# Top-256 of 1024 scores: 32 rounds of max-and-replace on VectorE, against a search for the threshold's bits on ScalarE and GpSimd

## The chip, the cores and the metric

The kernel runs on the 8 cores of one Trainium2 chip. A core has a TensorE for matrix products, a VectorE (DVE) and a ScalarE (ACT) for elementwise work, a GpSimd (POOL) and a SyncE (SP) that issues the transfers. The time is that of the device for the slowest core, in microseconds. The program is the same on all cores. Core c owns 128 of the 1024 tokens and computes what its own tokens need of the earlier ones again by itself; no data passes between cores.

## The reference

One layer of a streaming encoder: a joint projection of the normalized tokens feeds three mixers (sparse attention, sliding-window attention, a state-space scan with a short convolution), whose outputs are gated, merged and projected; cross-attention and a gated feed-forward follow. The change is in the sparse attention, where each of 128 queries takes the 256 best of up to 1024 keys:

```python
score = jnp.einsum('bqhs,bqh->bqs', jax.nn.relu(jnp.einsum('bqhd,bsd->bqhs', iqb, ik)), iwb)
score = jnp.where(admissible[None], score, -jnp.inf)
_, idx = lax.top_k(score, top_k)          # top_k = 256, ties go to the lower index
```

All arithmetic is fp32 in the reference.

## The kernel before

A core keeps its queries on the 128 partitions and the 1024 keys along the free axis, so the scores are one tile `sc` of 128x1024 floats.

**Weights.** 200 chunks of 512 KB stream through a ring of 7 buffers (`wraw`). Every chunk is split into two fp32r parts: ScalarE copies it into `wH` (L1113), and then VectorE (L1512, by `rest_chunks`) or GpSimd (L564) subtracts to get `wL`. There are 5 slots for split chunks. The list `on_pool` says which engine makes `wL`: GpSimd has the chunks of the convolution's inputs (one chunk of 1024x128 each, 12 of them) and every third of the others as far as gate5 and swa0. TensorE waits for `wL` (`lo_ready`) and does three matmuls for each product, `hi*hi + hi*lo + lo*hi`. Every engine runs its instructions strictly in the order in which they are written, so a split that is written behind other work of VectorE comes after that work.

**Order of the program around the change.**
1. Index scores: TensorE makes 8 heads, ScalarE takes the relu, VectorE adds them into `sc` (L1627). The first two convolution products (`conv_c`) are interleaved.
2. Convolution stage, steps t = 0 to 11: TensorE makes product t (`conv_in`, L756 to L758, 48 matmuls, from t = 2 on), ScalarE the first tap (L1215), VectorE three more taps (`taps`, L1668) and for the x channels `weigh_x` (L1680), ScalarE the SiLU. Product t+2 takes the PSUM banks that the taps of t have left. Behind each step's taps VectorE does the splits of `rest_past(...)` and then `top_rounds(n)`.
3. Projections z0, z1, sq0, sq1, gate2, gate3 of 4 chunks each, with VectorE's splits and small preparations between them. TensorE takes a chunk as soon as its split is there.
4. Sliding attention (8 steps) with the chunks of gate0 and gate1 in between.
5. Sparse attention (16 heads) with the chunks of gate4, gate5 and swa0 in between. It needs `sc` as a mask of 0 and -1e30.

**The top-k.** A round is MAX8 (L1652), which finds the 8 largest of each row, and MATCH_REPLACE8 (L1648), which overwrites them with -3e38. The 32 rounds are spread: three behind the taps of each of t = 1 to 9, one at t = 10, one each in sq0 and sq1, the rest in the sliding attention. In the end L1778 turns "overwritten" into the mask.

**GpSimd.** Besides its splits it runs a few blocks by name, each ahead of a given chunk (`besides`). `memory_rest` splits both halves of the normalized memory (`mL`, L539) ahead of gate5's first chunk. Each half waits until ScalarE has written `mH`, which ScalarE does at the end of its steps u = 2 and u = 4 of the sparse attention.

## Time and profile before

| | |
|---|---|
| median of 3 runs | 662.36 us (662.05 to 731.95) |
| profiled execution, its own time | 662.37 us |
| its span on the slowest core | 660.6 us (the cores: 654.5 to 660.6) |
| TensorE busy | 603.0 us (91%) |
| VectorE busy | 512.5 us (78%) |
| ScalarE busy | 374.4 us (57%) |
| GpSimd busy | 94.1 us (14%) |

The span runs from the first to the last instruction of a core; about 1.8 us of the time lies around it. Busy time is an average over stages: TensorE is never idle from 130 to 232 us, and it is idle for most of 8 us before 350 us. Times in the text such as "at 230 us" count from the span's start.

### The profile page before, as it was taken

The page shows a single profiled execution, that of the slowest core. Times are in us where ns is not written, and L with a number is a line of the kernel's source. Part 1 is how long each engine was busy: PE and PEld are TensorE (multiplying, and loading weights), DVE is VectorE, ACT ScalarE, POOL GpSimd, SP SyncE. Part 2 cuts the span into 40 slices and gives each one's busy share as a digit, 9 for nine tenths or more (in the row PEclk, how much of TensorE's full clock was granted, in tenths as well). Part 3 has the DMA queues.
Part 4 walks back from the last instruction along what each step waited for, and adds up shares of the span by engine and source line. Part 5 has one row for each costly group of instructions (what it writes and reads, how often), then busy time and mean ns, then how long its engine had stood idle before and what let it go on. Part 6 is the DMA issues. An engine that isn't in the chain of part 4 may idle for free.

```text
span 660.6 us, 8300 instructions; the slowest of 8 cores (654.5 to 660.6 us)
## 1 busy us (share of the span) xinstructions
PE 603.0 (91%) x3167; PEld 508.5 (77%) x3167; DVE 512.5 (78%) x603; ACT 374.4 (57%) x522; POOL 94.1 (14%) x52
## 2 busy tenths in 40 slices
PE   7989999999999996659878999989989989999996
PEld 7989988888888884449666888778867767788884
DVE  3686779999999778787842575798898848899983
ACT  5765664342222377538662654667575636988881
POOL 2011375112110124212024101000000000000000
PEclk8999999999999999889997999979999999999998
DMA  8853662101101187565304331367989857999960
GB/s 246 286 151 118 184 197 66 64 32 63 35 33 33 62 264 244 151 204 161 96 0 138 118 96 34 118 197 232 325 267 337 285 146 242 336 338 312 338 219 32
DMA packets 31704, 112.29 MB, mean 170 GB/s; under 512 B 3760, under 2 KB 4144, under 8 KB 31664
## 3 DMA queue, kind: packets, MB, share of 16 engines
q1 hardware_dynamic: 31664, 111.76, 53.5%
q8 instruction: 25, 0.41, 0.3%
q14 instruction: 15, 0.12, 0.1%
HBM read 111.22 MB, written 0.52 MB: 169 GB/s over the span
## 4 chain that ended last, share of the span: by engine, by line
PE 76%; DVE 14%; ACT 4%; issue 3%; DMA 2%; POOL 1%; SPq 0%; DVEq 0%; ACTq 0%
PE ps L577 24%; PE ps L602 6%; PE ps L756 6%; PE ps L758 6%; PE ps L757 6%; DVE wL L1512 5%; PE ps L914 4%; PE ps L830 2%; PE ps L832 2%; PE ps L831 2%; DMA kvt<-in_x_win 2%; PE ps L780 2%; PE ps L1084 2%; PE ps L1086 2%; PE ps L1085 2%
## 5 line engine op out<-in xcount | busy, mean ns | idle before, releaser
L1113 ACT ACTIVATE wH<-wraw 128x1024 fp32r<-128x1024 f32 x151 | 156.2, 1054 | 36.5 <-PE ps L577 24.4
L1512 DVE TENSOR_TENSOR wL<-wraw,wH 128x1024 fp32r<-128x1024 f32 x120 | 154.6, 1317 | 18.4 <-ACT wH L1113 15.5
L564 POOL TENSOR_TENSOR wL<-wraw,wH 128x1024 fp32r<-128x1024 f32 x31 | 75.8, 2448 | 227.8 <-ACT wH L1113 227.8
L577 PE MATMUL ps<-wH,a0H 128*128 128x512 f32 x128 | 55.1, 430 | 26.1 <-DVE wL L1512 15.7
L756 PE MATMUL ps<-uH,wH 128*128 128x512 f32 x160 | 64.2, 401 | 0.6 <-DVE sc L1627 0.6
L757 PE MATMUL ps<-uL,wH 128*128 128x512 f32 x160 | 63.2, 395 | 0.0
L758 PE MATMUL ps<-uH,wL 128*128 128x512 f32 x160 | 63.2, 395 | 0.0
L577 PE MATMUL ps<-wH,a1H 128*128 128x512 f32 (+1 forms) x144 | 56.5, 392 | 1.8 <-ACT xv L1442 0.8
L1512 DVE TENSOR_TENSOR wL<-wffn,wH 128x1024 fp32r<-128x1024 f32 x45 | 52.8, 1221 | 5.6 <-ACT wH L1113 4.5
L577 PE MATMUL ps<-wH,a1L 128*128 128x512 f32 (+1 forms) x144 | 55.4, 384 | 0.0
L577 PE MATMUL ps<-wL,a1H 128*128 128x512 f32 (+1 forms) x144 | 55.1, 383 | 0.0
L577 PE MATMUL ps<-wL,a0H 128*128 128x512 f32 x128 | 53.9, 421 | 0.0
L577 PE MATMUL ps<-wH,a0L 128*128 128x512 f32 x128 | 53.2, 416 | 0.0
L577 PEld LDWEIGHTS ps<-wH,a0H 128*128 128x128 f32 x128 | 25.4, 198 | 34.1 <-issue 18.3
L1113 ACT ACTIVATE wH<-wffn 128x1024 fp32r<-128x1024 f32 x45 | 46.5, 1058 | 8.2 <-PE ps L577 4.9
L1668 DVE SCALAR_TENSOR_TENSOR acc<-ps,pcol,acc 128x1023 f32<-128x1023 f32 (+5 forms) x36 | 41.3, 1146 | 6.3 <-ACT acc L1215 5.4
L914 PEld LDWEIGHTS ps<-kvt,pT 128*128 128x128 f32 x256 | 37.8, 193 | 9.6 <-ACT pT L1353 5.8
L1652 DVE MAX8 small<-sc 128x8 f32<-128x1024 f32 x32 | 39.2, 1225 | 0.7
L914 PE MATMUL ps<-kvt,pT 128*128 128x64 f32 x256 | 36.1, 266 | 3.6 <-ACT pT L1353 2.1
L1648 DVE MATCH_REPLACE8 sc<-small,sc 128x1024 f32<-128x1024 f32 x32 | 38.7, 1210 | 0.0
L1346 ACT ACTIVATE tmp<-tmp,small 128x1024 f32<-128x1024 f32 x16 | 19.9, 1241 | 32.5 <-DVE small L1827 32.5
L756 PEld LDWEIGHTS ps<-uH,wH 128*128 128x128 f32 x160 | 30.0, 188 | 8.0 <-DVE sc L1627 1.0
(299 smaller groups left out, 1268.5 us busy)
## 6 DMA issues: line engine op xcount, KB each, us to landing
wraw<-in_wstream SPq DMA_DIRECT2D x151, 512.0 KB, 6.0
wffn<-in_wstream SPq DMA_DIRECT2D x45, 512.0 KB, 12.7
xin<-in_x_win SPq DMA_DIRECT2D x4, 512.0 KB, 9.5
wraw<-in_wstream SPq DMA_DIRECT2D x4, 344.0 KB, 9.8
kvt<-in_x_win SPq DMA_DIRECT2D x2, 512.0 KB, 9.8
sc<-in_x_win SPq DMA_DIRECT2D x2, 512.0 KB, 8.9
xv<-in_mem SPq DMA_DIRECT2D x2, 512.0 KB, 8.7
sc<-in_bar SPq DMA_DIRECT2D x1, 512.0 KB, 4.2
```

The source lines that it names most:

```text
L564: pool.tensor_tensor(lo, src, hi.bitcast(F32), ALU.subtract).then_inc(w_lo_p, 1)
L577: done = mm(*args, **kwargs)
L602: last = turn(dst[:, k * P:(k + 1) * P], src[:, k * P:(k + 1) * P], ident[:, :])
L756: mm(dst, w, uH[:, b0:b1, k, :], start=(k == 0), stop=False)
L757: mm(dst, w, uL[:, b0:b1, k, :], start=False, stop=False)
L758: last = mm(dst, wl, uH[:, b0:b1, k, :], start=False, stop=(k == KT - 1))
L914: ins = mm(ps[:, bank_no(f"dv{half}"), o:o + HD], pT[:, u % 2, b * P:(b + 1) * P], kvt[:, b, HD:2 * HD], start=(b == 0), stop=(b == NB - 1))
L1113: act.activation(hi, src, ACT.Copy).then_inc(w_hi, 1)
L1512: dve.tensor_tensor(lo, src, hi.bitcast(F32), ALU.subtract).then_inc(w_lo_d, 1)
L1648: dve.match_replace(out=sc[:, :], in_to_replace=sm_(M8, 8), in_values=sc[:, :], imm_value=TAKEN).then_inc(tk_rep, 1)
L1652: dve.max(sm_(M8, 8), sc[:, :]).then_inc(tk_max, 1)
L1668: dve.scalar_tensor_tensor(out=acc[:, t % 2, a + back:S], in0=conv_out(t)[:, 0:S - a - back], scalar=col(CW + tap * XC + j), in1=acc[:, t ...
```

## The change

The threshold, which is the 256th largest score of each row, is found bit by bit instead of by rounds.

- **ScalarE counts.** 32 passes of `Sign` over the 1024 scores, each with a running sum (`counted`, L1292 and L1295 of the new file). The first pass compares with 0 and fixes the threshold's sign, and the next 31 each compare with a candidate magnitude. They stand in steps t = 2 to 9, four in each: behind the first tap, behind the chunk's copy, and two behind the SiLU.
- **GpSimd keeps the candidate.** It waits for each pass's sum, decides the bit (TENSOR_SCALAR), adds it in integers (TENSOR_TENSOR) and sets the next candidate (TENSOR_TENSOR, not waited for by ScalarE); all of them are 128x1. 30 memsets of constants are added at the start.
- **VectorE marks.** One count of what lies above the threshold in t = 10 (`above_threshold`), and in t = 11 seven instructions (`taken`): two 128x1, and five of 128x1024 (count, compare, running sum, choose the ties, add). All 32 rounds are gone.
- **Splits.** The 10 chunks of the convolution's products t = 2 to 11 go from GpSimd to VectorE.
- **`memory_rest`** is cut in two: one half ahead of gate5's last chunk, one in swa0.

VectorE (DVE) at the index heads and convolution steps 0 and 1; `sc` are the scores, `acc` the convolution's rows. Before:

```order
L1627 SCALAR_TENSOR_TENSOR sc<-ps,small,sc 128x1024
L1668 SCALAR_TENSOR_TENSOR acc<-ps,pcol,acc 128x255
L1668 SCALAR_TENSOR_TENSOR acc<-ps,pcol,acc 128x254
L1668 SCALAR_TENSOR_TENSOR acc<-ps,pcol,acc 128x253
L1668 SCALAR_TENSOR_TENSOR acc<-ps,pcol,acc 128x255
```

VectorE at the same place, after the change:

```order
L1689 SCALAR_TENSOR_TENSOR sc<-ps,small,sc 128x1024
L1733 SCALAR_TENSOR_TENSOR acc<-ps,pcol,acc 128x255
L1733 SCALAR_TENSOR_TENSOR acc<-ps,pcol,acc 128x254
L1733 SCALAR_TENSOR_TENSOR acc<-ps,pcol,acc 128x253
L1574 TENSOR_TENSOR wL<-wraw,wH 128x1024 x3
L1733 SCALAR_TENSOR_TENSOR acc<-ps,pcol,acc 128x255
```

The three splits behind the taps of step 0 are those of chunks 20, 21 and 22, the inputs of products t = 2, 3 and 4. They were GpSimd's before.

VectorE at convolution step 11 (t = 11), after the change; the L1574 rows at the end are the splits of z1:

```order
L1733 SCALAR_TENSOR_TENSOR acc<-ps,pcol,acc 128x1021
L1745 TENSOR_TENSOR xw<-ps,dts 128x7x128
L1710 TENSOR_TENSOR small<-small 128x1
L1712 TENSOR_SCALAR counted,small<-sc,small 128x1024
L1713 TENSOR_SCALAR sc<-sc,small 128x1024
L1715 SCALAR_TENSOR_TENSOR tmp<-sc 128x1024
L1716 TENSOR_SCALAR small<-small 128x1
L1718 SCALAR_TENSOR_TENSOR sc<-tmp,small,sc 128x1024
L1721 TENSOR_TENSOR sc<-sc,counted 128x1024
L1574 TENSOR_TENSOR wL<-wraw,wH 128x1024 x3
```

Before the change nothing stood between the xw row and the splits.

GpSimd (POOL) from gate4 to dsa0, before (`mL` is the memory's low part, `bar` and `xk` take the scan's inputs):

```order
L539 TENSOR_TENSOR mL<-xkT,mH 128x1024 x2
L564 TENSOR_TENSOR wL<-wraw,wH 128x1024 x2
L543 TENSOR_TENSOR bar<-xin,dts 128x1024
L564 TENSOR_TENSOR wL<-wraw,wH 128x1024
```

and after:

```order
L603 TENSOR_TENSOR wL<-wraw,wH 128x1024 x13
L578 TENSOR_TENSOR mL<-xkT,mH 128x1024
L603 TENSOR_TENSOR wL<-wraw,wH 128x1024
L582 TENSOR_TENSOR bar<-xin,dts 128x1024
L578 TENSOR_TENSOR mL<-xkT,mH 128x1024
L603 TENSOR_TENSOR wL<-wraw,wH 128x1024
```

Gate5's first chunk is now the last of the 13, ahead of both mL.

The diff, cut to its core:

```diff
-    on_pool = [n == P or (c % 3 == 0 and c < tiles["swa1"][0]) for c, (_, _, _, _, n) in enumerate(chunks)]
+    on_pool = [n == P and c < tiles[f"xbc{XBC_ORDER[2]}"][0] or n != P and c % 3 == 0 and c < tiles["swa1"][0] for c, (_, _, _, _, n) in enumerate(chunks)]
...
+            for j in range(TK_PASSES - 2):
+                pool.memset(steps[:, j:j + 1], -2 ** j).then_inc(tk_set, 1)
+            pool.wait_ge(tk_set, TK_PASSES - 2)
...
-            def memory_rest():
-                for m in range(MT):
-                    pool.wait_ge(m_hi, m + 1)
-                    pool.tensor_tensor(flat(mL[:, m, :, :]), mem_g[:, m, :], flat(mH[:, m, :, :]).bitcast(F32), ALU.subtract)\
-                        .then_inc(m_lo, 1)
+            def as_int(c):
+                return sm_(c).bitcast(I32)
+            def threshold():
+                pool.memset(sm_(TMAG), 2.0).then_inc(tk_mag, 1)
+                pool.wait_ge(tk_mag, 1)
+                pool.tensor_tensor(as_int(TREST), as_int(TMAG), steps[:, TK_PASSES - 3:TK_PASSES - 2], ALU.add).then_inc(tk_mag, 1)
+                pool.wait_ge(tk_sum, 1)
+                pool.tensor_scalar(sm_(TSTEP), sm_(TSUM), float(S - 2 * TOPK), None, ALU.is_gt).then_inc(tk_mag, 1)
+                pool.wait_ge(tk_mag, 3)
+                pool.tensor_scalar(sm_(TLIM), sm_(TSTEP), -2.0 * (S - 2 * TOPK) - 1.0, float(S - 2 * TOPK), ALU.mult, ALU.add).then_inc(tk_mag, 1)
+                pool.tensor_scalar(sm_(TOVER), sm_(TSTEP), float(S + 1 - 2 * TOPK), float(TOPK), ALU.mult, ALU.add).then_inc(tk_mag, 1)
+                pool.tensor_scalar(sm_(TNEG), sm_(TSTEP), 2.0, -1.0, ALU.mult, ALU.add).then_inc(tk_mag, 1)
+                pool.tensor_scalar(sm_(TPOS), sm_(TSTEP), -2.0, 1.0, ALU.mult, ALU.add).then_inc(tk_mag, 1)
+                pool.wait_ge(tk_mag, 7)
+                for i in range(1, TK_PASSES):
+                    bit = TK_PASSES - 1 - i
+                    pool.wait_ge(tk_sum, i + 1)
+                    pool.tensor_scalar(as_int(TSTEP), sm_(TSUM), sm_(TLIM), float(2 ** bit), ALU.is_le, ALU.mult).then_inc(tk_mag, 1)
+                    pool.wait_ge(tk_mag, 3 * i + 5)
+                    pool.tensor_tensor(as_int(TMAG), as_int(TREST), as_int(TSTEP), ALU.add).then_inc(tk_mag, 1)
+                    pool.wait_ge(tk_mag, 3 * i + 6)
+                    if bit:
+                        j = max(bit - 2, 0)
+                        pool.tensor_tensor(as_int(TREST), as_int(TMAG), steps[:, j:j + 1], ALU.add).then_inc(tk_mag, 1)
+                pool.wait_ge(tk_val, 1)
+                pool.tensor_scalar(as_int(TSTEP), sm_(TOUT), sm_(TOVER), 1.0, ALU.is_ge, ALU.mult).then_inc(tk_mag, 1)
+                pool.wait_ge(tk_mag, 3 * TK_PASSES + 4)
+                pool.tensor_tensor(as_int(TVAL), as_int(TMAG), as_int(TSTEP), ALU.add).then_inc(tk_mag, 1)
+            def memory_rest(m):
+                pool.wait_ge(m_hi, m + 1)
+                pool.tensor_tensor(flat(mL[:, m, :, :]), mem_g[:, m, :], flat(mH[:, m, :, :]).bitcast(F32), ALU.subtract)\
+                    .then_inc(m_lo, 1)
...
-            besides = {tiles[f"xbc{XBC_ORDER[2]}"][0]: own_norms, tiles[f"xbc{XBC_ORDER[4]}"][0]: own_scaled,
-                       tiles["swa0"][0]: own_x, tiles["dsa0"][0]: own_skip, tiles["gate5"][0]: memory_rest}
+            besides = {tiles[f"xbc{XBC_ORDER[2]}"][0]: own_norms, tiles[f"xbc{XBC_ORDER[4]}"][0]: own_scaled, tiles[f"xbc{XBC_ORDER[4]}"][0] + 1: threshold,
+                       tiles["swa0"][0]: own_x, tiles["dsa0"][0]: own_skip, c_sparse + N_SPLIT + 2: lambda: memory_rest(0), c_sparse + N_SPLIT + 4: lambda: memory_rest(1)}
...
                         .then_inc(bt_cp, 1)
+            passes = [0]
+            def count_passes(n):
+                for _ in range(n):
+                    i = passes[0]
+                    if i == TK_PASSES:
+                        return
+                    passes[0] += 1
+                    if i == 0:
+                        act.wait_ge(ix_acc, IDX_HEADS + 1)
+                        act.activation(counted[:, :], sc[:, :], ACT.Sign, scale=-1.0, accum_out=sm_(TSUM)).then_inc(tk_sum, 1)
+                    else:
+                        act.wait_ge(tk_mag, 7 if i == 1 else 3 * i + 3)
+                        act.activation(counted[:, :], sc[:, :], ACT.Sign, scale=sm_(TNEG), bias=sm_(TMAG), accum_out=sm_(TSUM))\
+                            .then_inc(tk_sum, 1)
             act.wait_ge(p_ss, 2)
             root(sm_(N_Q, HEADS + NB), sm_(N_Q, HEADS + NB), 1.0 / HD, p_rs, 0)
             for t in range(XC):
                 first_tap(t)
+                if t >= 2:
+                    count_passes(1)
                 round_past(f"xbc{XBC_ORDER[t]}")
+                if t >= 2:
+                    count_passes(1)
                 if t == XC - 1:
                     round_past("z0", 2)
                 if t:
                     turned(t - 1)
                 silu(t)
+                if t >= 2:
+                    count_passes(2)
                 if t in (4, 5):
                     kept, part = ((a0H, uH), (a0L, uL))[t - 4]
...
-            rounds = [0]
-            def top_half():
-                i, replaces = divmod(rounds[0], 2)
-                if i == TOPK // 8:
-                    return
-                rounds[0] += 1
-                if replaces:
-                    dve.wait_ge(tk_max, i + 1)
-                    dve.match_replace(out=sc[:, :], in_to_replace=sm_(M8, 8), in_values=sc[:, :], imm_value=TAKEN).then_inc(tk_rep, 1)
-                else:
-                    if i:
-                        dve.wait_ge(tk_rep, i)
-                    dve.max(sm_(M8, 8), sc[:, :]).then_inc(tk_max, 1)
-            def top_rounds(n):
-                for _ in range(2 * n):
-                    top_half()
+            def above_threshold():
+                dve.wait_ge(tk_mag, 3 * TK_PASSES + 3)
+                dve.scalar_tensor_tensor(out=counted[:, :], in0=sc[:, :], scalar=sm_(TPOS), in1=sm_(TMAG).to_broadcast([P, S]), op0=ALU.mult,
+                                         op1=ALU.is_gt, accum_out=sm_(TOUT)).then_inc(tk_val, 1)
+            def taken():
+                dve.wait_ge(tk_mag, 3 * TK_PASSES + 5)
+                dve.tensor_tensor(sm_(TCUT), sm_(TVAL), sm_(TPOS), ALU.mult).then_inc(tk_val, 1)
+                dve.wait_ge(tk_val, 2)
+                dve.tensor_scalar(counted[:, :], sc[:, :], sm_(TCUT), 0.0, ALU.is_gt, ALU.add, accum_out=sm_(TGT)).then_inc(tk_val, 1)
+                dve.tensor_scalar(sc[:, :], sc[:, :], sm_(TCUT), None, ALU.is_equal).then_inc(tk_val, 1)
+                dve.wait_ge(tk_val, 4)
+                dve.tensor_tensor_scan(tmp[:, 1, :], sc[:, :], sc[:, :], 0.0, ALU.add, ALU.max).then_inc(tk_val, 1)
+                dve.tensor_scalar(sm_(TLEFT), sm_(TGT), -1.0, float(TOPK), ALU.mult, ALU.add).then_inc(tk_val, 1)
+                dve.wait_ge(tk_val, 6)
+                dve.scalar_tensor_tensor(out=sc[:, :], in0=tmp[:, 1, :], scalar=sm_(TLEFT), in1=sc[:, :], op0=ALU.is_le,
+                                         op1=ALU.mult).then_inc(tk_val, 1)
+                dve.wait_ge(tk_val, 7)
+                dve.tensor_tensor(sc[:, :], sc[:, :], counted[:, :], ALU.add).then_inc(tk_val, 1)
...
                 if t:
                     weigh_x(t - 1)
                 rest_past(f"xbc{XBC_ORDER[t]}")
-                top_rounds(3 if 0 < t < XC - 2 else 1 if t == XC - 2 else 0)
+                if t == XC - 2:
+                    above_threshold()
+                if t == XC - 1:
+                    taken()
             rest_past("z0")
             weigh_x(XC - 1)
...
-            top_rounds(1)
-            top_rounds(1)
...
-                if on_pool[c_sliding + u + AHEAD - 1]:
-                    top_half()
-            top_rounds(TOPK // 8)
-            dve.wait_ge(tk_rep, TOPK // 8)
-            dve.tensor_scalar(sc[:, :], sc[:, :], 0.5 * (TAKEN + BARRED), NEG, ALU.is_gt, ALU.mult).then_inc(masked, 1)
+            dve.wait_ge(tk_val, 8)
+            dve.tensor_scalar(sc[:, :], sc[:, :], -NEG, NEG, ALU.mult, ALU.add).then_inc(masked, 1)
```

## Rows read from the trace of the kernel before

**Rows 1.** Waits of TensorE, whole span: engine, line, waited for: us, times, longest.

```profile
PE ps L577 <- DVE wL L1512: 15.7, 7, 4.4
PE ps L577 <- POOL wL L564: 9.3, 2, 8.1
```

**Rows 2.** Page, part 5: the two instructions of a top-k round.

```profile
L1652 DVE MAX8 small<-sc 128x8 f32<-128x1024 f32 x32 | 39.2, 1225 | 0.7
L1648 DVE MATCH_REPLACE8 sc<-small,sc 128x1024 f32<-128x1024 f32 x32 | 38.7, 1210 | 0.0
```

**Rows 3.** Busy time in 130 to 232: length, engines (x instructions), clock, DMA, GB/s.

```profile
130.00:232.00 102.00, 102.00 (x476) 83.70 (x475) 95.66 (x101) 33.08 (x39) 14.36 (x6) 1.00 0.13 42
```

**Rows 4.** Timeline around the third conv product: start, us, engine, line, what [idle].

```profile
90.09 2.40 POOL L564 TENSOR_TENSOR wL<-wraw,wH 128x1024 fp32r<-128x1024 f32 x1
...
98.95 0.50 PE L756 MATMUL ps<-uH,wH 128*128 128x512 f32 x1 [0.60 <-DVE sc L1627]
...
103.04 1.52 DVE L1668 SCALAR_TENSOR_TENSOR acc<-ps,pcol,acc 128x255 f32<-128x255 f32 x3
```

**Rows 5.** Timeline of TensorE: first product after each of three idle times.

```profile
261.98 0.47 PE L577 MATMUL ps<-wH,a0H 128*128 128x512 f32 x1 [3.42 <-DVE wL L1512]
270.73 0.79 PE L577 MATMUL ps<-wH,a0H 128*128 128x512 f32 x1 [4.42 <-DVE wL L1512]
...
350.12 0.76 PE L577 MATMUL ps<-wH,a0H 128*128 128x512 f32 x1 [8.13 <-POOL wL L564]
```

**Rows 6.** TensorE's busy time and granted clock (before the DMA columns), by stretch.

```profile
270.70:272.70 2.00, 1.98 (x5) 0.50 0.46 154
272.70:274.70 2.00, 2.00 (x11) 0.66 0.27 109
355.00:356.00 1.00, 1.00 (x6) 0.50 1.13 250
356.00:357.00 1.00, 1.00 (x10) 1.00 0.81 262
```

**Rows 7.** Timeline of VectorE, TensorE and GpSimd, end of the conv stage.

```profile
225.32 3.92 DVE L1668 SCALAR_TENSOR_TENSOR acc<-ps,pcol,acc 128x1023 f32<-128x1023 f32 x3 [3.56 <-ACT acc L1215]
230.15 2.35 DVE L1512 TENSOR_TENSOR wL<-wraw,wH 128x1024 fp32r<-128x1024 f32 x2
...
232.62 2.40 POOL L564 TENSOR_TENSOR wL<-wraw,wH 128x1024 fp32r<-128x1024 f32 x1 [3.92 <-ACT wH L1113]
...
233.52 2.57 DVE L1512 TENSOR_TENSOR wL<-wraw,wH 128x1024 fp32r<-128x1024 f32 x1 [1.01 <-ACT wH L1113]
...
234.05 0.48 PE L577 MATMUL ps<-wH,a0H 128*128 128x512 f32 x1
```

**Rows 8.** Timeline of VectorE before the fourth chunk of gate2, one of two rounds.

```profile
258.15 1.23 DVE L1652 MAX8 small<-sc 128x8 f32<-128x1024 f32 x1
...
265.35 2.94 DVE L1698 TENSOR_TENSOR tmp<-s_tok 128x1024 f32<-128x1024 f32 x1
...
269.45 1.22 DVE L1512 TENSOR_TENSOR wL<-wraw,wH 128x1024 fp32r<-128x1024 f32 x1
```

**Rows 9.** Timeline of GpSimd before the first chunk of gate5.

```profile
345.35 2.34 POOL L539 TENSOR_TENSOR mL<-xkT,mH 128x1024 fp32r<-128x1024 f32 x1 [7.04 <-ACT mH L1377]
347.64 4.67 POOL L564 TENSOR_TENSOR wL<-wraw,wH 128x1024 fp32r<-128x1024 f32 x2
```

**Rows 10.** Groups by line: prices near those of the new operations.

```profile
L1286 ACT ACTIVATE pT<-xv 128x1024 f32<-128x1024 f32 x2 | 2.1, 1038 | 0.0
L1286 ACT ACTIVATION_READ_ACCUMULATOR pT<-xv 128x1 f32 x2 | 0.4, 186 | 0.0
L1778 DVE TENSOR_SCALAR sc<-sc 128x1024 f32<-128x1024 f32 x1 | 0.7, 695 | 0.0
...
L509 POOL TENSOR_SCALAR_AFFINE_SELECT tri<-ones 128x128 f32<-128x128 f32 x1 | 0.3, 293 | 0.0
L2092 POOL MEMSET const-bfloat16-1.0<- 128x1 bf16 x1 | 0.1, 101 | 0.0
```

More of the change, by code:

```diff
@@ L17 @@
 F32R = mybir.dt.float32r
+I32 = mybir.dt.int32
 ALU = mybir.AluOpType
@@ L50 @@
 TAKEN = -3e38
+TK_PASSES = 32
 BARRED = -1e38
@@ L187, in build @@
         mL = sb("mL", [P, MT, KT, P], F32R)
+        counted, steps = sb("counted", [P, S]), sb("steps", [P, 30], I32)
         wraw = sb("wraw", [P, N_RAW, WORDS])
@@ L281, in build @@
         ix_pe, ix_relu, ix_acc = sem("ix_pe"), sem("ix_relu"), sem("ix_acc")
-        tk_max, tk_rep, masked, swm_s = sem("tk_max"), sem("tk_rep"), sem("masked"), sem("swm_s")
+        tk_set, tk_sum, tk_mag, tk_val, masked, swm_s = (sem(x) for x in ("tk_set", "tk_sum", "tk_mag", "tk_val", "masked", "swm_s"))
         cv_first, cv_tap, cv_out, x_t, x_w, x_own, bt_cp, xs, xs_cp, bc_out = (
@@ L301, in build @@
         block = ctx.enter_context(nc.Block())
-        SSQ, RSTD, CKSS, CKRS, IKM, IKV, IXW, M8 = (8 * i for i in range(8))
+        SSQ, RSTD, CKSS, CKRS, IKM, IKV, IXW = (8 * i for i in range(7))
+        TSUM, TMAG, TREST, TSTEP, TLIM, TOVER, TNEG, TPOS = range(56, 64)
         DMAX, DNEG, DSUM, DREC, BMAX, BNEG, BSUM, BREC, BSNK = (64 + 16 * i for i in range(9))
@@ L310, in build @@
         N_NEG = 292
+        TOUT, TVAL, TCUT, TGT, TLEFT = range(308, 313)
         D_BANK = (4, 5, 7, 4)
```

## The prediction

> **What bounds the kernel now.** I read the waits of TensorE first, since it is busy 91% of the span. Two lines stand out: it waits for VectorE's splits for 15.7 us in 7 pieces and for GpSimd's for 9.3 us, of which 8.1 us are one piece [rows 1]. Next the costliest groups: a top-k round is 1.225 + 1.210 us of VectorE, so 32 rounds are some 78 us [rows 2], an eighth of the whole. That looks like the prize. The busy time by stretches says otherwise: from 130 to 232 us TensorE is busy for the full 102 us at full clock, VectorE for 95.7 us beside it, ScalarE for 33.1 us and GpSimd for 14.4 us [rows 3]. 28 of the 32 rounds lie in that convolution stage, under a TensorE that never stops, so taking them out moves nothing. What the change is worth is decided at four places where TensorE waits for a split, or will wait for one. At two of them it gains, at two it loses. I go through them in order of time.
>
> **1. Start of the third convolution product: lost.** Now TensorE begins product t = 2 at 98.95 us, having waited only 0.60 us for an index sum; GpSimd had split its chunk (20) since 90 us [rows 4]. After the change this split is VectorE's, and the order of instructions puts it behind the last index sum and the three taps of step 0. The taps run at 103.04 for 1.52 us, to 104.56 [rows 4]. A split takes 1.18 us (2.35 for two, [rows 7]). So product 2 can start at 104.56 + 1.18 = 105.74 us instead of 98.95: 6.8 us later. Nothing hides this: TensorE has no other instruction before that product. Before it TensorE ends at 98.35, so it idles for 7.4 us, and the clock comes with that. I read its price from three idle times. After 3.42 us of idleness the first matmul took 0.47 us, after 4.42 us 0.79 and after 8.13 us 0.76 [rows 5]. After the 8.13 us the granted clock was 0.50 (of 2.4 GHz, that is the 1.2 GHz level) from 350.1 to 356.0 us [rows 6], which costs half of 5.9 us, 2.9 us. After the 4.42 us it was 0.50 for 2 us and 0.66 for 2 us [rows 6]: 1.0 + 0.7 = 1.7 us. 7.4 us is nearer to the 8.13, so I take 2.9. Term 1: +6.8 + 2.9 = **+9.7 us**; ends 6.8 + 1.7 and 6.8 + 2.9. I see no way to below 6.8, as each of its pieces is a row.
>
> **The passes on ScalarE: nothing.** A pass is 1.04 us plus 0.19 for the read of the sum [rows 10], and 32 of them are 40 us. A step of the convolution lasts about 12 us (48 + 7 matmuls, at 102 us for 476, [rows 3]) and more where the state products come between. ScalarE is busy a third of it, 4 us, and four passes add 5. The round trip (sum to GpSimd, two 128x1 instructions, candidate back) is not in the trace. Its parts are near 0.10 us (memset of 128x1) and 0.29 us (select of 128x128) [rows 10], with a hand-over ahead of each, so about 1 us; the chunk's copy and the SiLU hide two of the four trips. 4 + 5 + 1 or 2 us is less than 12. If it were more, ScalarE's first tap could still be some 7 us late before product t+2 waited (12, less 1.2 for the first tap and 3.9 for three taps, [rows 7]). The cover is that slack; rival A is its loss. The 10 splits moved to VectorE (12 us) lie under the same TensorE, with 28 rounds (68 us) gone beside them. The 30 memsets are 3 us at the most, at the start, where GpSimd waits for its first chunk. The count in step 10 also lies in a stretch where VectorE was idle for 3.56 us [rows 7].
>
> **2. Marking in step 11: lost.** VectorE now ends `weigh_x` at 230.15 us and splits z1's first chunk at once; TensorE wants it at 234.05 [rows 7]. The split would be ready at 231.3, so there are 2.7 us of slack. The seven new instructions stand ahead of it. Priced: 2 x 0.2 for the small ones; equality 0.7 [rows 10]; count 0.7 to 1.2, taken 1.2 for its sum; the running sum, the choice and the addition 1.2 each, as other instructions with two inputs: 5.9 us. One GpSimd split falls into it (232.62 to 235.02), and a VectorE split beside it took 2.57 instead of 1.18 us [rows 7], so 1.4 more: 7.3 us. Chunk ready at 230.15 + 7.3 + 1.2 = 238.65, or 4.6 us late, and an idle time of that length costs 1.7 us of clock (above). Term 2: **+6.3 us**. Ends: all five at 0.7 gives 3.9 us and +1.2 without the clock; three at 2.57 gives 10.5 us and +7.8 + 1.7 = +9.5. No row shows a running sum.
>
> The Trainium skill, "DVE: opcode table, instruction layouts, handler registers and perf-mode slots", section "6. Datapath and trigger behaviour", speaks against this change here: the built-in scan feeds each result back to an earlier stage and runs at half throughput. By it, as an estimate, the running sum would be 2.3 us and the whole sum 1.1 us more. No run here shows it yet.
>
> **3. VectorE's stretch from 250 to 271: won.** Two rounds stand on the chain, one of them at 258.15, and behind them the square of s_tok and the split of gate2's fourth chunk (269.45) for which TensorE waits until 270.73 [rows 5, 8]. Both rounds go: 2 x 2.5 = 5.0 us (2.44 us and the load of the eight values). The square took 2.94 us where a reduction of the same size took 1.2, because a GpSimd split ran beside it; coming earlier it may miss that one: 0 to 1.7, taken 0.7. TensorE's idle time of 4.42 us falls below 3.42, after which the clock had not dropped [rows 5], so the 1.7 us of slow clock go too. Term 3: **-7.4 us**, ends -5.0 and -8.4. What is late next is VectorE's own preparation for the sliding attention, as now. The four half rounds in the sliding attention gain nothing: VectorE waits for TensorE after each.
>
> **4. Gate5's first chunk: won.** TensorE waits 8.13 us for it, until 350.12 [rows 5]. GpSimd had it behind the second half of the memory: mL at 345.35, which itself waited 7.04 us for ScalarE, then the split at 347.64 [rows 9]. After the change this chunk is ahead of both mL in GpSimd's order, and ScalarE's copy for it comes some steps earlier. The wait goes, and with it the slow clock: 8.1 + 2.9 = **-11.0 us**. Low end: only the wait, -8.1. Behind the two mL now stand gate5's last and swa0's third chunk, which are wanted 3 and 6 heads later; heads are about 5 us each, so they are there.
>
> **Sum.** 9.7 + 6.3 - 7.4 - 11.0 = -2.4. The profiled execution had 662.37 us, the median of the runs is 662.36, so they are one and the same. Forecast: 662.4 - 2.4 = **660.0 us**, within 2% (13 us, about what a measurement of this kernel can tell from no change). With all ends together: 8.5 + 1.2 - 8.4 - 11.0 = -9.7, that is 652.7; and 9.7 + 9.5 - 5.0 - 8.1 = +6.1, that is 668.5.
>
> **Rivals.**
> A, slower: the round trip through GpSimd is long and ScalarE becomes the bound of steps 2 to 9. Place: between the third and fourth pass of a step, and in the end between all of them. With a trip of c us four passes need 4 x (1.23 + c) a step, against about 12.5 for a step (55 matmuls at 0.214 us are 11.8, [rows 3], and two of the eight steps have a state product of 14 more). It decides from c = 2.1 us, where the 7 us of slack are used up in 8 steps. At 3 us a step is 16.9, and 8 x 4.4 - 7 = +28 us: 688 us. For it: no row shows a 128x1 arithmetic instruction of GpSimd, and VectorE can hold it up by a split's length. Against it: 0.10 and 0.29 us [rows 10]; it takes ten times the smallest. Chance 0.14.
> B, faster: terms 3 and 4 come as said, but the losses don't. The first stall would have to be absent (then 650.3), with a short marking besides 645. For it: VectorE has 60 us less to do in all. Against it: instructions keep their order, and the row at 103.04 stands ahead of that split. Chance 0.12.
> C, the gains at 3 and 4 are smaller, because another late engine takes the place of the wait (ScalarE's copies at gate5, GpSimd's splits in sq1): with half of both gone it is 669. It lies in the upper end; chance 0.14.
>
> **How the numbers follow.** Forecast 0.60, its own range 652.7 to 668.5; A 0.14, B 0.12, C 0.14. Range 651 to 673: it leaves out A and most of B. Faster by over 2% (below 649.1): 0.10, out of B. Slower by over 2% (above 675.6): 0.15, A and a tail of C. Within 2%: 0.75.
>
> **What would show it.** In the new profile: product 2 (the L756 of old) starts near 105.7 us after some 7 us of idleness, its first matmuls at clock 0.50; the convolution stage has TensorE at 100% again and all passes end before step 10. TensorE waits 4 to 5 us for z1's first chunk behind the marking. The wait of 4.4 us in gate2 and that of 8.1 us in gate5 are gone. It is wrong if ScalarE's passes lie bare (first taps later and later), if product 2 starts before 104, or if TensorE waits in the sparse attention for another chunk of GpSimd's.

## The result and the profile after

The changed kernel's profiled execution took 681.91 us, the kernel before 662.37 us. The ratio is 1.030 [1.027, 1.033], so the change made the kernel 3% slower where it was first timed. The forecast was 660.0 us. The time hides two different things. One is 13 us of lower granted clock, which later runs found on pairs of cores of both kernels. The other is some 6 us that belong to the change, where -2.4 had been forecast.

The spans and clocks of the cores (core, span, mean granted clock of TensorE), after:

```profile
core 0: 679.1 us, clock 0.925
...
core 4: 679.8 us, clock 0.925
...
die 0 (median of its cores): 677.9 us, clock 0.928
die 1 (median of its cores): 677.1 us, clock 0.931
```

The busy tenths in 40 slices of 17 us, from the page after (PE is TensorE, PEclk its granted clock):

```profile
PE   7989987999999969779999999989989998999996
PEclk8989997999999988776878888999998999999998
```

From the sixteenth to the 25th slice its clock is 0.6 to 0.8, though TensorE is busy for 7 to 9 tenths of each. By stretch (us, TensorE busy, granted clock, then the DMA columns), the same core:

```profile
110.00:232.00 122.00, 122.00 (x555) 0.99 0.12 39
262.00:268.00 6.00, 6.00 (x28) 0.81 1.00 343
400.00:410.00 10.00, 10.00 (x61) 0.81 0.32 105
422.00:428.00 6.00, 5.12 (x42) 1.00 0.00 0
```

From about 257 to 417 us all eight cores had 0.81 (of 2.4 GHz, so between the two levels of 1.2 and 2.4) wherever TensorE was busy and not at 0.50. Before the change no core had it in the profiled execution. TensorE's waits after, which answer to [rows 1]:

```profile
PE ps L616 <- DVE wL L1574: 15.7, 8, 6.1
PE ps L795 <- DVE wL L1574: 8.1, 1, 8.1
PE ps L881 <- DVE xkT L1810: 2.9, 1, 2.9
```

The 8.1 us for GpSimd's split are gone, and 8.1 us for VectorE's have come at the start of a convolution product. The first two places (start, us, engine, line, what, idle ahead of it in brackets):

```profile
103.61 1.52 DVE L1733 SCALAR_TENSOR_TENSOR acc<-ps,pcol,acc 128x255 f32<-128x255 f32 x3
105.05 4.07 DVE L1574 TENSOR_TENSOR wL<-wraw,wH 128x1024 fp32r<-128x1024 f32 x3
...
106.99 0.76 PE L795 MATMUL ps<-uH,wH 128*128 128x512 f32 x1 [8.06 <-DVE wL L1574]
```

This answers to [rows 4]: product 2 begins at 106.99 behind the taps and one split, as forecast (105.7). And the marking, VectorE with GpSimd's split beside it and TensorE's wait behind it:

```profile
240.67 1.28 DVE L1712 TENSOR_SCALAR_CACHE_REDUCE counted<-sc,small 128x1024 f32<-128x1024 f32 x1
...
242.66 2.29 DVE L1715 TENSOR_TENSOR_SCAN tmp<-sc 128x1024 f32<-128x1024 f32 x1
...
245.03 3.13 DVE L1718 SCALAR_TENSOR_TENSOR sc<-tmp,small,sc 128x1024 f32<-128x1024 f32 x1
248.20 1.23 DVE L1721 TENSOR_TENSOR sc<-sc,counted 128x1024 f32<-128x1024 f32 x1
...
242.95 4.13 POOL L603 TENSOR_TENSOR wL<-wraw,wH 128x1024 fp32r<-128x1024 f32 x1 [3.92 <-ACT wH L1152]
...
250.71 0.77 PE L616 MATMUL ps<-wH,a0H 128*128 128x512 f32 x1 [6.07 <-DVE wL L1574]
```

The marking runs from 240.49 to 249.4 us, 8.9 us instead of the 7.3 priced. The running sum is 2.29 us, and the choice (L1718) took 3.13 us beside a split of GpSimd's that itself took 4.13 for 2.4. In `both_back` below no split runs beside the choice, and it takes 1.28 us. The groups of the search (busy us, mean ns, idle before):

```profile
L1295 ACT ACTIVATE counted<-sc,small 128x1024 f32<-128x1024 f32 x31 | 38.3, 1235 | 5.9 <-POOL small L566 5.6 <-POOL small L559 0.3
L564 POOL TENSOR_SCALAR small<-small 128x1 int32<-128x1 f32 x31 | 9.1, 294 | 65.8 <-ACT counted L1295 65.8
L566 POOL TENSOR_TENSOR small<-small 128x1 int32<-128x1 int32 x31 | 8.9, 288 | 2.6
```

ScalarE waited for the candidate 5.6 us in 8 places, 0.7 us each: these are the fourth passes of the steps. With the 0.19 us in which ScalarE reads the sum, the trip to GpSimd and back is 0.9 us (0.29 + 0.19 on GpSimd and the hand-overs). TensorE is busy for all 122 us from 110 to 232. The passes are hidden.

Many executions of both kernels and of most variants below had this clock of 0.81, for about 160 us at a time and mostly on two, four or six cores, so below I call the cores without it (by their mean clock and span, where there is no profile) undisturbed, and compare those.

### The profile page after: what moved, and what is told of

Read it like the earlier page. It is cut to its first block, busy times and chain, and to the rows that moved or that the text cites. A ratio compares the mean times of both kernels' runs of the same rounds, so it can differ in the third digit from the quotient of the medians.

```text
span 679.8 us, 8412 instructions; the slowest of 8 cores (676.1 to 679.8 us)
## 1 busy us (share of the span) xinstructions
PE 627.5 (92%) x3167; PEld 531.5 (78%) x3167; DVE 459.0 (68%) x527; ACT 414.9 (61%) x586; POOL 100.5 (15%) x173
## 4 chain that ended last, share of the span: by engine, by line
PE 79%; DVE 14%; issue 3%; ACT 2%; DMA 1%; SPq 0%; DVEq 0%; ACTq 0%
PE ps L616 24%; PE ps L641 7%; PE ps L795 6%; PE ps L796 6%; PE ps L797 6%; DVE wL L1574 6%; PE ps L953 4%; PE ps L869 2%; PE ps L871 2%; PE ps L870 2%; PE ps L1123 2%; PE ps L661 2%; PE ps L663 2%; PE ps L662 2%; PE ps L1124 2%
## 5 line engine op out<-in xcount | busy, mean ns | idle before, releaser
L1574 DVE TENSOR_TENSOR wL<-wraw,wH 128x1024 fp32r<-128x1024 f32 x130 | 169.6, 1334 | 17.8 <-ACT wH L1152 15.1
L603 POOL TENSOR_TENSOR wL<-wraw,wH 128x1024 fp32r<-128x1024 f32 x21 | 54.2, 2581 | 144.4 <-ACT wH L1152 144.4
L616 PE MATMUL ps<-wH,a0H 128*128 128x512 f32 x128 | 58.3, 456 | 17.0 <-DVE wL L1574 15.7
L616 PE MATMUL ps<-wL,a0H 128*128 128x512 f32 x128 | 57.0, 445 | 0.0
L616 PE MATMUL ps<-wH,a0L 128*128 128x512 f32 x128 | 56.8, 444 | 0.0
L1574 DVE TENSOR_TENSOR wL<-wffn,wH 128x1024 fp32r<-128x1024 f32 x45 | 52.8, 1221 | 5.6 <-ACT wH L1152 4.3
L953 PEld LDWEIGHTS ps<-kvt,pT 128*128 128x128 f32 x256 | 42.5, 214 | 7.7 <-ACT pT L1415 4.3
L953 PE MATMUL ps<-kvt,pT 128*128 128x64 f32 x256 | 40.0, 286 | 2.2 <-DVE pT L1896 0.9
L1295 ACT ACTIVATE counted<-sc,small 128x1024 f32<-128x1024 f32 x31 | 38.3, 1235 | 5.9 <-POOL small L566 5.6
L797 PEld LDWEIGHTS ps<-uH,wL 128*128 128x128 f32 x160 | 30.6, 191 | 7.5
L796 PEld LDWEIGHTS ps<-uL,wH 128*128 128x128 f32 x160 | 30.6, 191 | 7.2
```

The source lines that it names most:

```text
L603: pool.tensor_tensor(lo, src, hi.bitcast(F32), ALU.subtract).then_inc(w_lo_p, 1)
L616: done = mm(*args, **kwargs)
L796: mm(dst, w, uL[:, b0:b1, k, :], start=False, stop=False)
L797: last = mm(dst, wl, uH[:, b0:b1, k, :], start=False, stop=(k == KT - 1))
L953: ins = mm(ps[:, bank_no(f"dv{half}"), o:o + HD], pT[:, u % 2, b * P:(b + 1) * P], kvt[:, b, HD:2 * HD], start=(b == 0), stop=(b == NB - 1))
L1295: act.activation(counted[:, :], sc[:, :], ACT.Sign, scale=sm_(TNEG), bias=sm_(TMAG), accum_out=sm_(TSUM))\
```

## The experiments

**Is it one of the idle times that brings 0.81?** After the result there were three theories. Theory 1: TensorE's second idle time, behind the marking, brings it, since 0.81 begins a few us after it in all cores. Theory 2: neither idle time does, but the rest of the change. Theory 3: the first idle time does, at 99 to 107 us. Four kernels undo or imitate the two.

`split_back`, the changed kernel with the splits of products 2 to 4 on GpSimd again:

```diff
-    on_pool = [n == P and c < tiles[f"xbc{XBC_ORDER[2]}"][0] or ...
+    on_pool = [n == P and c < tiles[f"xbc{XBC_ORDER[5]}"][0] or ...
```

> The changed kernel with the splits of chunks 20, 21 and 22 given back to GpSimd; the rest as changed. In the profile of the changed kernel three things stand out: the third convolution product starts 7 us late, z1's first chunk is 6 us late behind the marking, and from about 257 to 417 us every core shows a granted clock of 0.81 although TensorE is busy. Theory 1 (the stall at z1, at which all cores stop and start again together after a long dense stretch, sets off the 0.81): the product is back at 99 us, which gives 9.7 us, the 0.81 stays; 682 - 10 = 672 us. Theory 2 (the load of the passes beside the products sets it off): the same 672 us with the 0.81. Theory 3 (the stall ahead of the third product is what sets it off, later on): the 0.81 goes, and the time is 682 - 10 - 20 = about 652 us.

Measured: 661.86 us, cores 650.2 to 660.1, none with 0.81. Undisturbed cores of all its executions are at 656.6 us on average. The wait at the first place is gone:

```profile
PE ps L616 <- DVE wL L1574: 16.3, 7, 6.1
PE ps L881 <- DVE xkT L1810: 4.8, 1, 4.8
```

The 6.1 us behind the marking stand and 0.81 did not come, which is against theory 1. The time is 10 us above what theory 3 had: I had taken 0.81 at 20 us, and it costs the changed kernel 13.

`mark_early`, the changed kernel with the whole marking behind the splits of step 9:

```diff
-                if t == XC - 2:
+                if t == XC - 3:
                     above_threshold()
-                if t == XC - 1:
                     taken()
```

> The changed kernel with both parts of the marking behind the taps of step 9, where VectorE waits 9 us for ScalarE, instead of in steps 10 and 11; chunks 20 to 22 stay with VectorE. The marking (10 us) should lie under the products there and z1's first chunk be in time. Theory 1 (stall at z1): the 6 us of wait, 2 us of slow clock and the whole stretch at 0.81 (160 us at 0.81, about 20 us lost) go: 652 us. Theory 2 (load of the passes): only the stall goes, the 0.81 comes all the same: 682 - 8 = 674 us. Theory 3 (stall ahead of the third product): 674 us too, with the 0.81.

Measured: 665.84 us, cores 657.1 to 663.7, none with 0.81; undisturbed average 659.9. The first idle time stands, which is against theory 3. The wait behind the marking is gone, but the marking now makes the taps of step 10 late, and TensorE waits 1.85 us for acc (L1265).

`both_back` has both edits.

> Both edits: chunks 20 to 22 split by GpSimd, and the marking behind step 9. Neither stall is left. Theories 1 and 3: no stretch at 0.81, and the gains of gate2 and gate5 (7.4 and 11.0 us by the prediction) stand alone: 662.4 - 18.4 = 644 us. Theory 2 (load of the passes): the 0.81 stays, 644 + 20 = 664 us.

Measured: 654.27 us, cores 644.6 to 652.5 (average 650.1) at clocks of 0.978 to 0.989, 10 us above the 644 expected from the gains of the prediction, which are taken apart below. Theory 2 is out too, as far as one profiled execution of each can say: what is left of the change brings no 0.81 by itself. In all their executions 4 of 32 cores (`split_back`), 4 of 32 (`mark_early`) and 10 of 32 (`both_back`) had the lower clock, so none of the edits keeps it away.

`before_stall` is the kernel before with seven dependent additions of 128x1024 ahead of z0's splits of step 11:

```diff
...
+            dve.memset(idle[:, :], 0.0).then_inc(du, 1)
+            for i in range(7):
+                dve.wait_ge(du, i + 1)
+                dve.tensor_tensor(idle[:, :], idle[:, :], idle[:, :], ALU.add).then_inc(du, 1)
             rest_past("z0")
             weigh_x(XC - 1)
```

> The kernel before, with nothing changed but a memset and seven additions of 128x1024 on VectorE (about 9 us) ahead of z1's splits, at the place where the marking stands: a stall of about 6 us of TensorE at z1 and no pass of ScalarE anywhere. They compute nothing that is used. Theory 1: the 0.81 comes here too, from some 10 us behind the stall on: 662 + 6 + 2 + 15 to 20 = 685 us or more. Theory 2 (load of the passes) and theory 3: only the stall and its slow clock, 670 us, with full clock from 260 us on.

Measured: 690.96 us. The added work made TensorE wait 9.1 us instead of some 6. This looks like theory 1, and is not. Its cores:

```profile
core 0: 669.9 us, clock 0.964
core 1: 670.7 us, clock 0.966
core 2: 689.2 us, clock 0.919
core 3: 688.5 us, clock 0.925
...
core 6: 677.6 us, clock 0.935
core 7: 683.3 us, clock 0.932
```

Cores 2 and 3 had 0.81 from 18 to 177 us, long before the added stall. A row of core 2, and one of core 6 right behind the stall, where the clock is full:

```profile
50.00:60.00 10.00, 10.00 (x52) 0.81 0.34 83
...
256.00:266.00 10.00, 8.83 (x40) 1.00 0.96 307
```

On cores 6 and 7 it came at 294 us, 50 us after the stall, and cores 0, 1, 4 and 5, which had the same stall, never had it. The lower clock comes to pairs of neighbours, for some 160 us, and not behind the stall alone. In the same session the kernel before had it too, in 20 of 56 cores.

**The change or the place?** The theories were put anew. S: both idle times together bring it. P: both and the work of the passes beside them. R: it comes to pairs of cores of any kernel. `after_again` is the changed kernel as it is.

> The changed kernel as it is, timed again beside the kernel before and the three below. In its profile all eight cores had a granted clock of 0.81 from 257 to 417 us, which costs about 19 us. Theory S (the two idle times of TensorE, at 98 and at 241 us, bring it together) and theory P (it needs the two idle times and the passes' work beside TensorE) both say that it is there again in nearly every core of nearly every execution: 681 to 683 us, cores at 676 to 680. Theory R (an episode that comes to pairs of cores of any kernel by chance, and came to all eight here by the state of the chip) says that most cores are at 659 to 663 us, and the ratio to the kernel before about 1.00 with an interval that shows it.

Measured: in 20 of 48 cores of its executions, in the kernel before in 38 of 88. Undisturbed cores averaged 665.4 us against 659.0 (also 659.0 in the other two sessions), and the one execution without any 0.81 took 671.59 us. One execution of the kernel before had it on all eight cores (704.40 us).

`before_two` is `before_stall` with chunk 20's split on VectorE as well:

```diff
+    on_pool = [n == P and c != tiles[f"xbc{XBC_ORDER[2]}"][0] or (...
```

> The kernel before, with all its rounds and no pass, but with both idle times of the changed kernel: chunk 20 is VectorE's, behind the taps of step 0, and seven dependent additions of 128x1024 stand on VectorE ahead of z0's splits of step 11. The waits alone cost 6.8 + 2.9 and about 8 us: 662 + 18 = 680 with cores at 677 at full clock. Theory S: the clock of 0.81 comes besides on all cores at about 257 us, 19 us more, 699. Theories P and R: no such clock but by chance, 680.

Measured: 685.72 us, both idle times in all eight cores (679.6 to 684.0, clock 0.949 to 0.967) and 0.81 in none of the profiled ones, in 18 of 48 in all. Theory S falls. Undisturbed cores averaged 681.6, where 677 had been expected.

`small_passes` is the changed kernel with passes over `[:, 0:8]` of the scores, so that the marked keys are not the best 256.

> The changed kernel with passes over 8 of the 1024 scores, so that the keys that it marks are not the 256 best; both idle times of TensorE stand as in the changed kernel, and ScalarE has some 30 us less to do in the convolution stage. Theory S: the clock of 0.81 is there on all cores as in the changed kernel, 681 us. Theory P: it is gone, 662 us. Theory R: as often as in the changed kernel run beside it, where that is rare in both.

Measured: 0.81 in 14 of 48; undisturbed cores 664.6 us, against 665.4 with full passes. So the full passes cost 0.8 us at the most, and P has no support.

`after_third`, the changed kernel in a third session:

> The changed kernel once more, beside the kernel before, to count in how many cores the granted clock of 0.81 comes. Where it was first profiled it was there in nearly all cores of all executions; in the second place in 20 of 48, against 38 of 88 of the kernel before. If it is the change's, its share here is again far above that of the kernel before. If it belongs to pairs of cores of any kernel, the two shares are alike. At full clock the cores' stages give 10.2 + 8.3 - 3.6 - 7.1 = +7.8 us against the kernel before: undisturbed cores at 664 to 668, fastest executions 670 to 672.

Measured: 16 of 48, against 22 of 136 of the kernel before; undisturbed cores 664.8, the one execution without 0.81 at 672.12 us. Its profiled execution shows both cases in one program:

```profile
core 0: 676.4 us, clock 0.930
core 1: 677.2 us, clock 0.932
core 2: 662.2 us, clock 0.969
core 3: 662.7 us, clock 0.974
...
core 6: 660.6 us, clock 0.968
```

So two sessions of three don't contradict R. What it does not explain is the first, where 42 of 48 cores had it. That stays open.

**The four terms at full clock.** Places in the program can be timed in each core: the start of product 2, of z0, of gate2's first wait, of the sliding attention (its wait for xkT), and the 2.9 us wait in the projections that follow. The table has the mean over undisturbed cores of the profiled execution, and in brackets how much less than full clock was granted in the stretch (the sum over its 1-us windows of one less the clock, idle time included).

| | start of product 2 | to z0 | to gate2 | to sliding | to the wait at 431 |
|---|---|---|---|---|---|
| before (8 cores) | 98.5 | 128.6 (0) | 23.6 (0) | 38.9 (3.8) | 140.1 (6.8) |
| changed, third session (6) | 106.3 | 130.7 (2.0) | 32.1 (3.4) | 34.5 (3.7) | 131.3 (2.4) |
| before_first (6) | 105.8 | 130.5 (1.9) | 23.6 (0) | 38.0 (2.6) | 139.9 (6.4) |
| rounds_out (8) | 98.9 | 128.6 (0) | 23.6 (0) | 34.6 (3.1) | 141.0 (7.8) |
| memory_cut (8) | 99.0 | 128.6 (0) | 23.6 (0) | 38.1 (3.2) | 133.7 (4.9) |
| both_back (8) | 99.3 | 131.1 (0.4) | 23.6 (0) | 35.2 (0.9) | 133.2 (5.0) |
| gate5_vector (8) | 99.1 | 130.9 (0.2) | 23.6 (0) | 35.1 (1.3) | 132.1 (4.7) |

The starts differ by up to 1 us between executions; the rest of the program lasts 228 to 229 us in all. Taken apart by what TensorE did, the stretch to sliding has 14.8 us of idleness before, 10.0 changed and 10.9 in `rounds_out`, and in its busy time the lower clock cost 3.2, 3.4 and 2.6 us. The stretch to 431 has 16.0 us of idleness before, 9.2 changed and 9.1 in `memory_cut`, and the lower clock cost 4.4, 2.3 and 5.0 us.

`before_first` is term 1 alone (the `on_pool` line of `before_two`):

> The kernel before, but for chunk 20, whose split is VectorE's behind the taps of step 0: the first idle time alone, term 1 of the prediction. It says +9.7 us: 672. If VectorE, which has the rounds besides here, then runs late in the later steps it is a little more. No theory has the clock of 0.81 here except by chance.

Measured: undisturbed cores 667.6, +8.6 us; the wait is the 8.1 us of the changed kernel. Its first stretches give +7.3 + 1.9.

`rounds_out`, term 3 alone:

```diff
-                if i == TOPK // 8:
+                if i == TOPK // 8 - 2:
...
-            top_rounds(1)
             rest_past("sq1", 2)
-            top_rounds(1)
```

> The kernel before without the two top-k rounds in sq0 and sq1; they are left out wholly, so that 240 of the 256 keys are taken. Term 3 alone. The prediction has -7.4 us. By the stages so far it is -3.6 on the mean of the cores: VectorE has 5.0 us less, but two of its splits now run beside GpSimd's (4.00 for 2.35 us, 3.01 for 2.16) where the rounds, which GpSimd does not slow, had run beside them: -2.4 us, and the lower clock of those cores whose idle time is shorter.

Measured: ratio 0.995 [0.994, 0.997], -4.3 us in its stretch, undisturbed cores 656.0 for 659.0. The two rounds are left out wholly, so that 240 of the 256 keys are taken. VectorE in `both_back`, core 3, shows what took part of the rest:

```profile
260.73 4.00 DVE L1574 TENSOR_TENSOR wL<-wraw,wH 128x1024 fp32r<-128x1024 f32 x2
264.65 1.21 DVE L1765 TENSOR_TENSOR tmp<-s_tok 128x1024 f32<-128x1024 f32 x1
...
267.03 3.01 DVE L1574 TENSOR_TENSOR wL<-wraw,wH 128x1024 fp32r<-128x1024 f32 x1
```

On the same core of the kernel before these splits took 2.35 and 2.16 us, as the rounds ran beside GpSimd's split instead. In `rounds_out` VectorE's square of s_tok now waits for ScalarE. On core 4:

```profile
260.01 2.02 DVE L1698 TENSOR_TENSOR tmp<-s_tok 128x1024 f32<-128x1024 f32 x1 [1.76 <-ACT s_tok L1259]
```

That square took 3.08 us on the same core before, so there it still gains. On core 3 it had no collision before (1.22 us), and in `rounds_out` it takes 2.00 behind a wait of 2.39. From the start of the two splits ahead of the projections' preparations to the end of gate2's fourth split VectorE needs 5.4 us less on core 4, 3.9 on core 3, and 2.4 less on core 3 of `both_back`. So between nothing and 2.6 of the 5.0 us went back, by core and kernel.

`memory_cut`, term 4 alone, with the memory's halves moved as in the change:

```diff
-            def memory_rest():
-                for m in range(MT):
+            def memory_rest(m):
...
-  tiles["gate5"][0]: memory_rest}
+  c_sparse + N_SPLIT + 2: lambda: memory_rest(0), c_sparse + N_SPLIT + 4: lambda: memory_rest(1)}
```

> The kernel before with only the memory's two halves moved, one to gate5's last chunk and one to swa0: term 4 alone. The prediction has -11.0 us: cores at 648, 651 in all. By the stages of the kernels run so far it is -7: gate5's split, now early, falls on the small VectorE sum L1785 (0.18 us, 2.37 in the later kernels) ahead of y_tok, TensorE waits 1.6 us for y_tok, another 1.6 for pT, and its clock falls for 6 us: cores at 652, 655 in all.

Measured: 656.64 us, ratio 0.992 [0.989, 0.994], undisturbed cores 651.7 for 659.0, and -6.4 us in its stretch. Core 3 of it, VectorE and GpSimd:

```profile
317.20 2.33 DVE L1784 TENSOR_TENSOR small<-small 128x16 f32<-128x16 f32 x1 [1.07 <-ACT small L1326]
...
317.15 2.36 POOL L563 TENSOR_TENSOR wL<-wraw,wH 128x1024 fp32r<-128x1024 f32 x1 [6.15 <-ACT wH L1112]
```

A sum of 128x16 takes as long as GpSimd's split of 128x1024, which was at 344 us before and is now early. On core 0 TensorE then waits for y_tok, as on six of the eight cores:

```profile
323.18 1.09 PE L601 MATMUL ps<-ident,y_tok 128*128 128x128 f32 x8 [1.62 <-DVE y_tok L1790]
```

`gate5_vector` is `both_back` with that split on VectorE:

```diff
-  ... or n != P and c % 3 == 0 and c < tiles["swa1"][0]
+  ... or n != P and c % 3 == 0 and c != tiles["gate5"][0] and c < tiles["swa1"][0]
```

> The changed kernel with convolution splits 2 to 4 back on GpSimd and the marking in step 9 (both as in the run of both together), and gate5's first chunk split by VectorE instead of GpSimd. If GpSimd's split beside L1847 is what makes y_tok late: that instruction is 0.2 us again, the wait of 1.6 us for y_tok is gone, and with it the lower clock behind the next wait, 1.6 + 3.3 us: cores at 644 to 645 for 649 to 650. Rival: the added split of 1.2 us on VectorE makes the copy of pT late, and TensorE waits for that instead: no gain.

Measured: 652.72 us, ratio 0.985 [0.983, 0.987], the best of all. The sum is short again and the wait for y_tok gone:

```profile
318.69 0.18 DVE L1847 TENSOR_TENSOR small<-small 128x16 f32<-128x16 f32 x1 [2.39 <-ACT small L1389]
```

But the stretch became 1.1 us shorter and not 4.9, cores averaging 649.4 for 650.1. The expectation was wrong in its second half: the stretch of 0.50 did not go with the wait, it moved. Core 3 of `both_back` had full clock from 320 to 324 us and 0.50 from 331 to 337:

```profile
320.00:324.00 4.00, 2.39 (x15) 1.00 0.00 0
331.00:337.00 6.00, 6.00 (x23) 0.50 0.00 0
```

Core 3 of `gate5_vector` has part of the lower clock in each:

```profile
320.00:324.00 4.00, 4.00 (x21) 0.84 0.00 0
331.00:337.00 6.00, 6.00 (x32) 0.72 0.19 69
```

## Why the prediction was wrong

The time came out 21.9 us above the forecast, and two steps of the prediction failed. The larger one is the clock: it was priced only as falls to 0.50 behind idle times, and everything else was taken at full clock. A stretch at 0.81, for which the sum had nothing and no rival stood, cost some 13 us. The range of the runs before, up to 731.95 us, may have been a sign of it, and the prediction passed it over. The other is the gains: terms 3 and 4 were put at -18.4 us and gave -13.2, because other waits and the lower clock took the places of those that went. Term 2 was 2.2 us too small besides.

**Term 1, right in its place and order, its sum partly by luck.** Said +6.8 + 2.9; the table has +7.8 + 2.1, and alone +7.3 + 1.9. Start and clock each missed by about 1 us, in opposite directions.

**The passes, right.** Trip 0.9 us for the "about 1 us" of the text, 100% busy TensorE, all passes over before step 10. Rival A fell with it, since c is far from 2.1 us.

**Term 2, the place right, the price too low.** Said +4.6 + 1.7, the table has +8.5: TensorE waited 6.07 us, and the clock was 0.50 from 248.7 to 255.5 us on core 4, of which the part behind the wait costs 2.4. The marking was 1.6 us longer than priced: the scan took 2.29 us for 1.2, and the choice beside GpSimd 3.13 for 1.2 + 1.4. (The upper end of this term has 10.5 us for three instructions at 2.57; with the other prices of that paragraph it is 10.0.) By "DVE: opcode table, instruction layouts, handler registers and perf-mode slots", section 6, of the Trainium skill the scan runs at half throughput. Here the trace agrees, 2.29 us for 1.23 of the addition of the same size.

**Terms 3 and 4, the waits right, the gains too large.** Said -7.4 and -11.0; the changed kernel has -4.4 and -8.8, and alone -4.3 and -6.4.

In term 3 the idleness fell by 4.8 us and not by 5.7, and the clock gave nothing back. Two readings of mine were of core 5 alone. The wait of 4.42 us is its own: at the same chunk the other cores waited 1.1 to 3.1 us. And the clock did not fall there after 3.42 us of idleness, but on each of the other seven cores (waits of 3.4 to 4.7 us there) it went to 0.50 within 2 us of the wait's end, before or behind. Core 1, before the change:

```profile
260.81 0.77 PE L577 MATMUL ps<-wH,a0H 128*128 128x512 f32 x1 [3.42 <-DVE wL L1512]
261.00:264.00 3.00, 3.00 (x8) 0.50 0.64 197
```

So "falls below 3.42, after which the clock had not dropped" was no ground for the 1.7 us. The idleness fell short at "the square may miss that split": I moved VectorE's work relative to GpSimd's and counted only the collision that might go, not those that would come. The rounds had been work of VectorE that GpSimd doesn't slow, and a split, which it does slow, took their place beside GpSimd's.

In term 4 the wait for gate5's split went, as forecast, and a wait of 1.6 us for y_tok came. Alone, the 2.9 us of clock did not come back: the 0.50 stood behind the later waits instead, and cost 5.0 us for 4.4. New waits in the place of old ones are the mechanism of rival C, with other engines than it named.

**Stretches at 0.50 can't be added up one by one.** Every term of mine carried its own clock price. Where idle times stand near each other, taking one away can move the 0.50 to another, as `memory_cut` and `gate5_vector` showed.

**Sum.** At full clock the table's stretches give 7.8 + 2.1 + 8.5 - 4.4 - 8.8 = +5.2 us and the undisturbed cores +5.8 to +6.4, where I said -2.4. The slowest core of an undisturbed execution is at 672 us in two sessions, 9 above 662 to 664. That alone would have been inside my range and within 2%.

**The rest, some 13 us** (cores at 677.7 on average for 664.8), is the clock of 0.81, which no term and no rival had. The runs show that it isn't brought by either idle time alone, nor by both without passes, and that other sessions gave it to both kernels, on pairs of cores. They don't show why the changed kernel had it in 42 of 48 cores in the first session (in the profiled execution from 257 us on all eight), while two of four executions of the kernel before took 662 us there. Whether the change makes it more frequent in some places stays open: it was 16 of 48 against 22 of 136 in one session, and 20 of 48 against 38 of 88 in another, which point in no common direction. Thus "slower by 3%" is shown for the first session, and "slower by about 1%" for the change at full clock.

## What to carry to other kernels

Work that lies under a busy engine is worth nothing when it goes, but its place is: look at which instructions will run beside GpSimd's once it is gone, and at every small one on the way to a wait. Read a wait and its clock on several cores before a term is built on it, as the slowest core's can be its own. A change can be cut into its terms and the good ones kept: here the memory's move and the rounds taken out gain 1.5% once the splits and the marking stand where VectorE has time and gate5's split is VectorE's. And before a difference of a few per cent is explained by a term, look at the granted clock of every core in every stretch, and time the kernel before again in the same session.

## What the hardware showed

- A clock of 0.81 on two neighbouring cores at a time, in both kernels. In every profiled execution that has it, it lasts 159 to 161 us. It costs 19 us each time in the kernel before (core 0 at 678 for 659) and 13 in the changed one. Outside the first session it began at 293 to 295 us on five pairs of cores, of both kernels, at 18 us on two, and once each at 84, 283 and 514 us, so it is bound to places in the program in part; why stays open. The Trainium skill, "TensorE: Matmul & The Clock Gate", Part 1, has a limiter that takes a whole die to 13/16 of the clock once three of its cores run dense products, for as long as they do. The figure agrees with 0.81. The extent does not: in the third session cores 0 and 1 had it while 2 and 3 of their die were at full clock, and after the change it ended at 417 us with TensorE busy for all of 410 to 420. The measurement decides.
- GpSimd's splits slow VectorE's instructions whose two tensor inputs both lie in SBUF, even one of 128x16 (0.18 to 2.33 us) and one of 128x1 (L1710 in `both_back`, 2.32 for 0.15). The taps, which take one input from PSUM (`acc<-ps`), kept their 1.28 us beside splits. The scan kept its 2.29 us, and there it was the split that took 4.13. GpSimd's splits never slowed MAX8, with one input, whose 32 instances on core 4 took 1216 to 1230 ns, nine of them beside a split:

```profile
L1652 DVE MAX8 small<-sc x32: 1216/1228/1230, 107.1 to 310.8; 128x8 f32<-128x1024 f32 x32
```

  "Advanced Engine Details and Errata", section "GPSIMD Details", of the Trainium skill has the two engines share an interface that VectorE's instructions with two inputs in SBUF need. The traces agree for these. One instruction with a single input was slowed too, a TENSOR_SCALAR of 128x1024 (L1523) of the kernel before, 1.77 us for 0.75.
- GpSimd's instructions on 128x1 take 0.29 us (TENSOR_SCALAR) and 0.19 us (TENSOR_TENSOR, up to 1.3 beside VectorE), and a decision that goes from ScalarE to it and back costs 0.9 us.
